# Prompt attention: the turned exponents become the weights, the values move, and each query's sums are divided out afterwards

## What was changed

For fox and window heads (`late = not mla`) the exponents are no longer scaled before they are turned. The turned exponents (128 keys by 128 queries) are the weights of the value product, and the values (64 columns) move, so that its result has a query on each partition. VectorE multiplies that by the inverses of the sums into `yrow`, TensorE turns `yrow` in the next round, and ScalarE copies the turned tile to `yT`. GpSimd has no scaling left there, and its side work (squares and scaling of the window heads during the fox stage) is issued in one piece. The latent heads stay as they are.

```diff
--- before.py
+++ after.py
@@ -1051,7 +1051,7 @@
             units += [(r, (0,), False), (r, (1,), True)]
     NU = len(units)
     sink = 1 if swa else 0
-    with own_semaphores(nc, "att", "clr ld x xh xl s m e n t tl th o y d iv pn dc", [("row", 2)]) as sem, \
+    with own_semaphores(nc, "att", "clr ld x xh xl s m e n t tl th o y d iv pn dc sc ty", [("row", 2)]) as sem, \
             ExitStack() as s:
         T = lambda n, shape, dt=F32: s.enter_context(nc.sbuf_tensor(n + kind + k.tag, shape, dt))
         qT = [T("qT" + n, [96, RQ, 2, P], F32R) for n in ("hi", "lo")]
@@ -1061,6 +1061,9 @@
         pT = T("pT", [P, 2, 2, 2 if swa else QT, P])
         st = T("st", [P, 3, NU, 2])
         nmax, tot, rtot = (st[:, n] for n in range(3))
+        late = not mla
+        if late:
+            inv, yrow = T("inv", [P, R, 2]), T("yrow", [P, 2, 2, HD])
         if swa:
             bias = T("bias", [P, SWAH, 2 * P])
         psS = s.enter_context(nc.psum_tensor("psS" + kind + k.tag, [P, 2, 2, 512], F32))
@@ -1068,8 +1071,8 @@
         psT = s.enter_context(nc.psum_tensor("psT" + kind + k.tag, [P, 8, P], F32))
         psO = s.enter_context(nc.psum_tensor("psO" + kind + k.tag, [P, 512], F32))
         (cleared, loaded, row_in, x_done, x_hi, x_lo, scored, maxed, expd, normed, turned, t_low, t_high, mixed,
-         y_done, dve_steps, inverted, pool_normed, dve_cleared) = (sem[n] for n in ("clr", "ld", "row", "x", "xh", "xl", "s", "m", "e", "n", "t", "tl",
-                                                "th", "o", "y", "d", "iv", "pn", "dc"))
+         y_done, dve_steps, inverted, pool_normed, dve_cleared, scaled, y_turned) = (sem[n] for n in ("clr", "ld", "row", "x", "xh", "xl", "s", "m", "e", "n", "t", "tl",
+                                                "th", "o", "y", "d", "iv", "pn", "dc", "sc", "ty"))
         ident = k.const[:, C_ID:C_ID + P]
 
         def width(r):
@@ -1124,7 +1127,9 @@
                     for n, (rows, value) in enumerate(jobs):
                         pool.memset(rows.bitcast(F32), value).then_inc(cleared, 1)
                         pool.wait_ge(cleared, n + 1)
-                for n, (j, w) in enumerate(shared):
+                if late and beside:
+                    beside.pool_upto(pool, NU)
+                for n, (j, w) in enumerate([] if late else shared):
                     if beside and j > n:
                         pool.wait_ge(pool_normed, n)
                         beside.pool_upto(pool, j - 4)
@@ -1133,7 +1138,7 @@
                         pool.wait_ge(pool_normed, n)
                     v = pr[:, j % NPR, :, 0:w]
                     pool.tensor_tensor(v, v, bcast(rtot[:, j, :], [P, 2, w], 2), ALU.mult).then_inc(pool_normed, 1)
-                if beside:
+                if beside and not late:
                     pool.wait_ge(pool_normed, len(shared))
                     beside.pool_upto(pool, NU)
 
@@ -1152,7 +1157,13 @@
 
                 for r in range(AHEAD):
                     turn_tile(r)
-                for m in range(NU + 3):
+                for m in range(NU + 3 + late):
+                    j = m - 4
+                    if late and 0 <= j < NU and units[j][2]:
+                        r = units[j][0]
+                        pe.wait_ge(scaled, r + 1)
+                        pe.transpose(psO[:, P:2 * P], yrow[:, r % 2].rearrange("p e d -> p (e d)"), ident)\
+                          .then_inc(y_turned, 1)
                     if m < NU:
                         r, es, ends = units[m]
                         p, i = divmod(r, QT)
@@ -1187,7 +1198,9 @@
                     if 0 <= j < NU:
                         r, es, _ = units[j]
                         nb = width(r) // P
-                        if len(es) == 2:
+                        if late:
+                            pe.wait_ge(expd, j + 1)
+                        elif len(es) == 2:
                             pe.wait_ge(pool_normed, shared_to(j))
                         else:
                             pe.wait_ge(normed, j + 1 - shared_to(j))
@@ -1206,10 +1219,14 @@
                         p, i = divmod(r, QT)
                         pe.wait_ge(t_low, j + 1)
                         pe.wait_ge(t_high, j + 1)
+                        nb = width(r) // P
                         if r:
                             pe.wait_ge(y_done, r)
-                        nb = width(r) // P
-                        for b in range(nb):
+                        for e in range(2 if late else 0):
+                            for b in range(nb):
+                                last = pe.matmul(psO[:, 64 * e:64 * e + HD], pT[:, r % 2, e, b, :],
+                                                 v_of(kv_of(2 * p + e), first(i) + b), start=(b == 0), stop=(b == nb - 1))
+                        for b in range(0 if late else nb):
                             for e in range(2):
                                 last = pe.matmul(psO[64 * e:64 * e + HD, 0:P],
                                                  v_of(kv_of(2 * p + e), first(i) + b), pT[:, r % 2, e, b, :],
@@ -1227,7 +1244,17 @@
 
                 for r in range(AHEAD):
                     high_part(r)
-                for m in range(NU + 3):
+                def take_y(j):
+                    if 0 <= j < NU and units[j][2]:
+                        r = units[j][0]
+                        p, i = divmod(r, QT)
+                        act.wait_ge(y_turned if late else mixed, r + 1)
+                        act.activation(yT[:, yc + p, i * P:(i + 1) * P], psO[:, P:2 * P] if late else psO[:, 0:P],
+                                       ACT.Copy).then_inc(y_done, 1)
+
+                for m in range(NU + 3 + late):
+                    if late:
+                        take_y(m - 4)
                     if next_tile(m):
                         high_part(next_tile(m))
                     j = m - 2
@@ -1253,12 +1280,8 @@
                             last = act.activation(dst[:, 0:w], src[:, 0:w], ACT.Exp, bias=nmax[:, m, n:n + 1],
                                                   accum_out=tot[:, m, n:n + 1])
                         last.then_inc(expd, 1)
-                    j = m - 3
-                    if 0 <= j < NU and units[j][2]:
-                        r = units[j][0]
-                        p, i = divmod(r, QT)
-                        act.wait_ge(mixed, r + 1)
-                        act.activation(yT[:, yc + p, i * P:(i + 1) * P], psO[:, 0:P], ACT.Copy).then_inc(y_done, 1)
+                    if not late:
+                        take_y(m - 3)
                     if beside:
                         beside.scalar(act, m - 3)
 
@@ -1286,7 +1309,7 @@
                     low_part(r)
                 if swa:
                     dve.wait_ge(loaded, 16)
-                for m in range(NU + 2):
+                for m in range(NU + 2 + 2 * late):
                     if m < NU:
                         r, es, _ = units[m]
                         w, h = width(r), 2 * (r // QT)
@@ -1304,8 +1327,11 @@
                         r, es, _ = units[j]
                         w = width(r)
                         dve.wait_ge(expd, j + 1)
-                        inverse = dve.reciprocal(rtot[:, j, 0:len(es)], tot[:, j, 0:len(es)])
-                        if len(es) == 2:
+                        inverse = dve.reciprocal(inv[:, r, es[0]:es[-1] + 1] if late else rtot[:, j, 0:len(es)],
+                                                 tot[:, j, 0:len(es)])
+                        if late:
+                            inverse.then_inc(inverted, 1)
+                        elif len(es) == 2:
                             inverse.then_inc(inverted, 1)
                         else:
                             own.after(inverse)
@@ -1324,6 +1350,15 @@
                             dve.tensor_copy(pT[:, r % 2, es[0], 4:nb, :], psT[:, 4:nb, :]).then_inc(t_high, 1)
                     if next_tile(m):
                         low_part(next_tile(m))
+                    j = m - 3
+                    if late and 0 <= j < NU and units[j][2]:
+                        r = units[j][0]
+                        dve.wait_ge(inverted, j + 1)
+                        dve.wait_ge(mixed, r + 1)
+                        if r >= 2:
+                            dve.wait_ge(y_turned, r - 1)
+                        dve.tensor_tensor(yrow[:, r % 2], psO[:, 0:P].rearrange("p (e d) -> p e d", e=2),
+                                          bcast(inv[:, r, :], [P, 2, HD], 2), ALU.mult).then_inc(scaled, 1)
                     if beside:
                         beside.vector(dve, m - 2)
 
```

## What the kernel has to compute

```python
# fox: causal over all keys, 1024 queries in blocks of 128
s = jnp.einsum('bqhd,bkhd->bhqk', qb, k) * scale
s = s + swapaxes(fq)[..., :, None] - swapaxes(fk)[..., None, :]
s = jnp.where(allowed, s, NEG_INF)
p = jax.nn.softmax(s, axis=-1)
y = jnp.einsum('bhqk,bkhd->bqhd', p, v)

# sliding window: 128 keys back in chunks of 64, with a sink in the sum
m = jnp.maximum(jnp.max(s, axis=-1, keepdims=True), sink)
e = jnp.exp(s - m)
p = e / (jnp.sum(e, axis=-1, keepdims=True) + jnp.exp(sink - m))
y = jnp.einsum('bcngqk,bcknd->bcqngd', p, vb)
```

## Where the time went without the edit

| | |
|---|---|
| time, median of 3 runs | 3150.83 us (3137.93 to 3152.77) |
| the profiled execution: time / span | 3160.54 us / 3158.7 us |
| TensorE busy (whole span) | 2943.3 us, 93% |
| VectorE busy | 1572.9 us, 50% |
| ScalarE busy | 994.8 us, 31% |
| GpSimd busy | 950.1 us, 30% |
| chain that ended last | TensorE's feed-forward and projection lines lead it |
| granted TensorE clock, mean | 0.953 of full speed |

### One profiled run, no edit

The page is one execution under the profiler, slowest core; times in us unless marked ns, Lnnn a source line. Parts: engine busy times, 40 slices in busy tenths (PEclk is TensorE's granted clock), DMA queues, the critical chain, the costliest instruction groups (busy, mean ns, idle before and its releaser), DMA issues. The chain is left out here.

```text
span 3158.7 us, 52087 instructions
## 1 busy us (share of the span) xinstructions
PE 2943.3 (93%) x20666; PEld 2767.2 (88%) x20666; DVE 1572.9 (50%) x2761; ACT 994.8 (31%) x2263; POOL 950.1 (30%) x676
## 2 busy tenths in 40 slices
PE   6997989689999999999999988978899999999998
PEld 6996765569999999999999977647799999999998
DVE  3337775654344444444452576757334444444443
ACT  4334664543311111111243355646332111111111
POOL 3112433224323222223241143514143222232320
PEclk9998988789999999999999988979899999999999
DMA  5120010013411111111221201000143111111111
GB/s 165 39 69 24 2 60 10 1 35 103 144 46 47 46 40 40 53 40 43 62 75 39 79 2 60 10 1 1 50 154 96 40 40 53 40 45 48 45 48 56
DMA packets 181286, 161.87 MB, mean 51 GB/s; under 512 B 17268, under 2 KB 168348, under 8 KB 180892
## 3 DMA queue, kind: packets, MB, share of 16 engines
q1 hardware_dynamic: 181148, 160.02, 16.2%
HBM read 129.97 MB, written 30.13 MB: 51 GB/s over the span
## 5 line engine op out<-in xcount | busy, mean ns | idle before, releaser
L2373 PE MATMUL bank_b<-x_hi,fwhi 128*128 128x352 f32 x2112 | 689.8, 327 | 5.7 <-POOL fwlo L2329 5.7
L2373 PE MATMUL bank_b<-x_hi,fwlo 128*128 128x352 f32 x2112 | 688.1, 326 | 0.0
L2373 PE MATMUL bank_b<-f_lo,fwhi 128*128 128x352 f32 x2112 | 686.4, 325 | 0.0
L2329 POOL TENSOR_TENSOR fwlo<-raw,fwhi 128x1024 fp32r<-128x1024 f32 x132 | 321.6, 2436 | 580.8 <-ACT fwhi L2454 568.8
L2373 PEld LDWEIGHTS bank_b<-x_hi,fwhi 128*128 128x128 f32 x2112 | 399.3, 189 | 6.9 <-POOL fwlo L2329 6.3
L2373 PEld LDWEIGHTS bank_b<-f_lo,fwhi 128*128 128x128 f32 x2112 | 401.5, 190 | 0.0
L2373 PEld LDWEIGHTS bank_b<-x_hi,fwlo 128*128 128x128 f32 x2112 | 398.1, 188 | 0.6
L2562 DVE TENSOR_TENSOR fx<-fx,bank_b 128x352 f32<-128x352 f32 x528 | 275.7, 522 | 242.7 <-PE bank_b L2403 242.7
L2403 PE MATMUL bank_b<-fuhi,fwhi 128*128 128x352 f32 x1056 | 343.9, 326 | 4.5 <-DVE fulo L2556 4.5
L2403 PE MATMUL bank_b<-fulo,fwhi 128*128 128x352 f32 x1056 | 345.6, 327 | 0.0
L2403 PE MATMUL bank_b<-fuhi,fwlo 128*128 128x352 f32 x1056 | 345.0, 327 | 0.0
(11 more groups left out here) (452 smaller groups left out, 6118.1 us busy)
## 6 DMA issues: line engine op xcount, KB each, us to landing
raw<-in_w_ffn_up SPq DMA_DIRECT2D x88, 512.0 KB, 3.8
raw<-in_w_ffn_down SPq DMA_DIRECT2D x44, 512.0 KB, 3.6
wraw<-in_w_in SPq DMA_DIRECT2D x18, 984.0 KB, 5.3
xs<-x_between SPq DMA_DIRECT2D x16, 528.0 KB, 3.9
x_between<-xs SPq DMA_DIRECT2D x16, 528.0 KB, 2.6
fx<-x_between SPq DMA_DIRECT2D x2, 4224.0 KB, 13.1
raw<-in_w_out SPq DMA_DIRECT2D x16, 512.0 KB, 5.3
x_between<-fx SPq DMA_DIRECT2D x3, 1408.0 KB, 5.7
```

What stands on the lines that cost most here:

```text
L2329: pool.tensor_tensor(self.wlo[:, r], self.raw[:, o % 2], self.whi[:, r].bitcast(F32), ALU.subtract)\
L2373: last = pe.matmul(bank[:, first_bank + t, 0:TN], w[:, role, c, :], x[:, c, self.cols(t)], start=(c == 0 and m == 0), stop=(c == DC - 1 an ...
```

## On the chip

The edit cost 4.0% of the run time.

The changed kernel takes 3271.01 us (median of 4 runs, 3259.41 to 3280.9) against 3151.8 us before (4 runs): 119 us more, ratio 1.0395 with a 95% interval of 1.036 to 1.0429. The profiled execution took 3280.9 us with a span of 3279.1 us, 120.4 us more than the span before.

A forecast was written before the change was run, and what follows sets the result against it. Fox and window stages were taken as a lock of three engines with TensorE's order fixed. Per layer, fox 25+3+23-12 = 39 us plus window 43; both layers 164 us more, predicted 3310 us, 8 in 10 between 3240 and 3370.

The forecast's parts named there:

- both mechanisms: Fox and window stages: wider 128-column weights load slower, and TensorE's turn of the result waits for VectorE's round and scaling.
- series: Scores, VectorE's round, scaling and turn in series: window rows about 4.6 us against 2.8, fox rows 23 us a layer.
- wide loads: Value product's 128-column weight loads take 113 ns, not 54: 25 us more in fox, 10 in window, per layer.
- turns: TensorE's transposes of the results add 3 us to each fox and window stage.
- waits of the early scaling gone: TensorE's idle waits saved by not scaling exponents early: 12 us credited in fox, 3 us in window, per layer.
- The fox rows' stall: TensorE's wait for VectorE's round in fox rows, mostly covered by the product: 0.75 to 1.2 us a row, 23 us.
- The rival: At full clock wide loads hide behind matmuls, the round is covered, only idle waits vanish: 3130 us; chance of faster 0.03.

## Afterwards

### Why the prediction was right, and where its terms were off

The time was forecast at 3310 us with a range of 3240 to 3370, slower with a chance of 0.95. Measured were 3271 us, 119 us more than before. The sign and both mechanisms held, and the sum was too large.

**The main cause is the place of the turn.** TensorE takes its matmuls in order, and the changed kernel has it wait for the scaled result ahead of the next scores, so scores, VectorE's round, scaling and turn come one after the other. In the profile TensorE was idle 72.3 us ahead of the turns. With that one block moved behind the scores, and everything else kept, the kernel took 3185.7 us in place of 3271.0, and the idle time ahead of the turns was 12.6 us. 85 of the 119 us thus go with the order and not with the work. In the stages of layer 2, where the granted clock differed least (0.94 and 0.92 against 0.94 and 0.94), the move gave 17 + 21 us; twice that, an estimate for both layers, is 76 us.

**The second cause is the width of the weights.** A record here is one entry of the trace, and a product of two f32 tiles takes two loads and two matmuls. The form before loaded 64 columns and sent the two heads of a pair to two halves of the array: 50 ns a record, and 105 ns once both heads were sent to one half (3228.0 us in place of 3146.5, the latent heads included). The new form loads 128 columns for 64 that move, and the load sets the pace: 112 ns a record, and 58 ns with half of the columns. The prediction had 54 and 113 ns, the latter scaled from a stage at half the clock; that step was right. Turning the product round alone made the kernel 41 us slower, and by the medians 51 us on top of a kernel with no scaling (42 us by the spans of the profiles).

The Trainium skill, in "TensorE: Matmul & The Clock Gate", section "LDWEIGHTS (loading the stationary operand)", gives the time of a load as columns / 1.2 in ns, by that page an estimate of 107 ns for 128 columns and 53 ns for 64. The trace agrees at a granted clock of 1.00: the measured 112 and 58 ns from load to load lie 5 and 8% above. The page's section "Weight-path perf modes" says that the fast weight load is not to be had for FP32 weights; no run here tried another type.

**Right mechanism, wrong size.** The prediction's sum of 164 us splits into +112 (series), +70 (wide loads), +12 (turns) and -30 us (waits of the early scaling gone). The runs give about +85, +51, +10 and -23. These four are steps of one chain of kernels from the one before to the changed one, so they add up to the whole difference (123 us) by the way they are taken; that they do is no second proof. The step of 10 us is smaller than the spread of one of its kernels.

- The series was mis-sized in the window stage. A full round was forecast at 4.6 us against 2.8 before. At a granted clock of 1.00 it took 3.75 to 3.88 us. The scores of a round were counted as 12 loads and 1.6 us; they are 6 loads, and from the turn's start to VectorE's next operation 1.1 us passed. The 2.8 was also too high, as it spread the stage's head and tail over its rounds: first to last score is 58.3 / 23 = 2.53 us a round before and 87.4 / 23 = 3.80 after. That is 29 and 26 us in the two layers, where 43 each were forecast.
- The fox rows' stall was put at 0.75 to 1.2 us; the trace has 27.4 / 48 = 0.57 us. TensorE's loads stood idle 1.43 us ahead of a turn behind a product of 4 loads, 0.80 behind one of 8 and 0.58 behind one of 12 or more: the longer the product, the more of VectorE's round it covers.
- The wide loads cost 19 us in a fox stage (25 forecast) and 1 us in a window stage (10 forecast). The forecast counted the loads rightly and overlooked what the narrow form had around them: gaps of 0.17 us and more ahead of a product and of the scores behind it, 7.5 us a stage, which are gone with the wide form. In the window stage the rest was free, as VectorE, busy 51.4 of 55 us inside the stage, sets the pace there. The forecast had itself noted that VectorE was nearly full.
- The waits removed gave 23 us and not 30, nearly all in the fox stage.
- The turns' 12 us came out near the 10 measured, in part by luck: the term was TensorE's time for the transposes, but with the turn moved the window stages alone are 4 us longer each than without scaling and turn, and VectorE's scaling of the result, 0.28 us in each of 24 rounds, is new work of the engine that sets the pace there.

**The rival did not occur.** It had the wide loads hidden and the round covered, at 3130 us. The window stage shows that the first half of it is nearly true where VectorE leads; the fox stages and the order of the turn refute the rest.

**Open.** Moving the block gained 25 us more than the wait it removed. An estimate from stage lengths and granted clocks (each length times what the clock lacks of 1.00): in the four stages the changed kernel's profile lost 57 us to the clock and the other's 28 us, which would cover it. But these were the slowest of four runs and the fastest of four, and over the whole runs the clocks overlap (0.948 to 0.956 against 0.953 to 0.960). Whether the idle gaps brought the clock down was not isolated.

### What to carry to other kernels

Before adding a step that hands a result to another engine and takes it back, ask where in the in-order queue the taking back stands: put independent work (here the next scores) between, or the engines take turns. When a product is turned round, count the weight columns as well as those that move, and whether two narrow products ran side by side in the halves of the array; at 64 columns moving against 128 loaded, the new form is paced by the load. Look also at the gaps around the form that goes: here they took 7.5 us a stage off the price. And price added work only against the engine that sets that stage's pace: the same loads cost 19 us in one stage and 1 us in the next.

### What the runs showed of the hardware that was not expected

In the changed kernel the first 35 us of the fox stage ran at a mean granted clock of 0.60, with only 155 matmul records in it, where the kernel with the turn moved had 0.88 and 245 records. This is the view of busy times in windows, of the changed kernel and then of the one with the turn moved:

```profile
275.00:310.00 35.00, 32.37 (x155) 30.11 (x154) 15.97 (x39) 13.71 (x43) 6.54 (x7) 0.60 0.01 2
```

```profile
276.00:311.00 35.00, 34.84 (x245) 33.11 (x242) 26.09 (x60) 21.75 (x60) 9.73 (x10) 0.88 0.01 2
```

At the lower of the two levels (1.2 GHz) the work takes longer, so busy time counted there is no measure of work: eight loads of a product took 0.97 us at a granted clock of 1.00 and 1.77 us at 0.54. Just before it fell in this stage, TensorE had been busy 1.12 of 2 us. Two microseconds in layer 2 with a longer gap, 0.70 of 2 us busy, were not followed by a fall:

```profile
286.00:288.00 2.00, 1.12 (x7) 1.00 (x8) 0.82 (x3) 1.34 (x5) 0.00 (x0) 1.00 0.00 0
288.00:290.00 2.00, 2.00 (x15) 2.00 (x14) 0.90 (x2) 0.65 (x2) 0.00 (x0) 0.64 0.00 0
```

```profile
1910.00:1912.00 2.00, 0.70 (x6) 0.52 (x6) 1.52 (x6) 1.81 (x7) 0.00 (x0) 1.00 0.00 0
1912.00:1914.00 2.00, 2.00 (x19) 1.92 (x17) 0.89 (x2) 0.74 (x3) 0.00 (x0) 1.00 0.00 0
```

The fox stage took 172.7 us in layer 1 and 162.9 us in layer 2, at mean clocks of 0.87 and 0.94. The changed kernel's four runs go the same way: 3259.41, 3264.0, 3278.02 and 3280.9 us at 0.956, 0.955, 0.949 and 0.948.

Also not expected were the gaps around narrow loads. With 64 weight columns the product's loads begin 0.17 us after the loads ahead of them have ended, and in the form before the next scores' loads begin 0.17 us after the product's. With 128 columns both gaps are absent. The one ahead of the product stayed when 64 of the 128 turned exponents were loaded, and when both heads went to one half of the array (9.8 and 10.1 us in all ahead of the fox products, 9.7 before). What causes them was not tested.
